# Running the first 48 tiles of an expert up-projection beside the choice of the experts

## The edit

The up-projection is cut into two linear stages, of 48 and of 80 tiles. The first runs right after the query projection, and the work of the choice is laid into its instruction streams by an object of the class `ExpertChoice`: TensorE makes the scores ahead of tile 0 and after it, and transposes the result after tile 47; VectorE does a few steps of the choice after every split, paced by an estimate of their columns from quarter 8 to quarter 168 of 192; the last sums of the softmax come after the last tile. The gelu of these tiles goes into the space of `gates`, and GpSimd copies it out to DRAM in 12 groups of 512 KB. Query, keys and the tensors of the choice lie in the part of `gates` that these tiles leave free. The dense gates are made as before. In the second stage GpSimd brings the saved gelu back, two tiles at a time, and VectorE multiplies each into its gates (class `Returned`) beside the other 80 tiles. Both stages are written out instead of looping. The class `Beside` has an empty method for each hook; `ModulationBeside`, used in the first block, keeps what it did. Nothing else is changed.

```diff
+EARLY_TILES = 48
...
-class ModulationBeside:
+class Beside:
...
+class ModulationBeside(Beside):
...
+    for at, layer in enumerate(layers):
+        layer.beside = beside if beside is not None and (beside.layers is None or at < beside.layers) else None
...
-                split_and_take(core, eng, make, take_of(layer), layer.rounds, layer.unroll, layer.quarters, layer.Q,
-                               follow, beside is not None)
+                make_layer = make
+                if make is make_lo and layer.beside is not None:
+                    def make_layer(core, dve, g, i, per, base):
+                        make_lo(core, dve, g, i, per, base)
+                        layer.beside.after_split(dve, i * per + g)
+                split_and_take(core, eng, make_layer, take_of(layer), layer.rounds, layer.unroll, layer.quarters, layer.Q,
+                               follow, layer.beside is not None)
                 if layer.steps and make is make_lo:
...
                         layer.shape(act, n, slots(layer, n, s)).then_inc(core.shaped, 1)
-                    if beside is not None:
+                    if layer.beside is not None:
                         at = layer.before + n * layer.turns
                         beside.scalar(act, range(at, at + layer.turns))
                 return take
+            if beside is not None:
+                beside.first_scalar(act)
             run(act, make_hi, source_of, take_of)
+            if beside is not None:
+                beside.last_scalar(act)
...
-                    if layer.shape is not None:
+                    if layer.shape is not None and layer.finish is not None:
                         dve.wait_ge(core.shaped, i * layer.unroll + (layer.S + s + 1))
                     elif layer.finish is not None:
                         dve.wait_ge(core.summed, i * layer.unroll + (layer.N + s + 3))
                     if layer.finish is not None:
                         layer.finish(dve, n, slots(layer, n, s))
+                    if layer.beside is not None:
+                        layer.beside.after_tile(dve, n)
                 return take
             run(dve, make_lo, source_of, take_of)
             if beside is not None:
-                beside.vector(dve)
+                beside.last_vector(dve)
...
-                        if beside is not None and (q + 1) * layer.turns % layer.quarters == 0:
+                        if layer.beside is not None and (q + 1) * layer.turns % layer.quarters == 0:
                             n = i * layer.unroll + s
                             beside.tensor(pe, layer.before + n * layer.turns + (q + 1) * layer.turns // layer.quarters - 1)
+            if beside is not None:
+                beside.first_tensor(pe)
             for layer in layers:
-                if beside is not None:
+                if layer.beside is not None:
                     for i in range(layer.rounds):
                         tiles(layer, i)
...
+class ExpertChoice(Beside):
+    def __init__(self, core, q, keys, turned, space, acts, saved, tiles, spare):
+        self.core, self.q, self.keys, self.turned, self.acts, self.saved, self.tiles = core, q, keys, turned, acts, saved, tiles
+        self.done = {n: core.sem(f"top_{n}") for n in ("scores", "copied", "shifted", "exp", "ready", "turned", "saved")}
+        self.shaped, self.quarters, self.steps, self.spent = core.shapes, 4 * (tiles - spare), None, 0
...
+    def issue(self, pool):
+        for g in range(self.tiles // 4):
+            pool.wait_ge(self.core.shaped, self.shaped + 4 * g + 4)
+            pool.dma_start(self.saved[g], self.acts[:, 4 * g:4 * g + 4, :]).then_inc(self.done["saved"], 16)
+        pool.wait_ge(self.done["saved"], 16 * (self.tiles // 4))
+    def scores(self, pe, t):
+        for a in range(2):
+            rows = slice(a * 64, a * 64 + 64)
+            for h in range(PEER_HEADS):
+                mm = pe.matmul(self.core.ps[:, 4 + 2 * a + h // 4, (h % 4) * P:(h % 4 + 1) * P],
+                               self.q[rows, h, t * P:(t + 1) * P], self.keys[rows, h, :], start=True, stop=True)
+            mm.then_inc(self.done["scores"], 1)
+    def first_tensor(self, pe):
+        self.scores(pe, 0)
+    def tensor(self, pe, t):
+        if t == 0:
+            pe.wait_ge(self.done["copied"], 2)
+            self.scores(pe, 1)
+        if t == self.tiles - 1:
+            for m in range(TT):
+                pe.wait_ge(self.done["ready"], m + 1)
+                for n in range(3):
+                    mm = pe.transpose(self.core.ps[:, 4 + m, n * P:(n + 1) * P],
+                                      self.chosen[:, m, n].rearrange("p h k -> p (h k)"), self.core.cst["ident"])
+                mm.then_inc(self.done["turned"], 1)
+    def copy_scores(self, act, t):
+        for a in range(2):
+            act.wait_ge(self.done["scores"], 2 * t + a + 1)
+            act.activation(self.sc[:, 2 * t + a].rearrange("p (b h) n -> p b (h n)", b=2),
+                           self.core.ps[:, 4 + 2 * a:6 + 2 * a, :], ACT.Copy).then_inc(self.done["copied"], 1)
+    def first_scalar(self, act):
+        self.copy_scores(act, 0)
+    def scalar(self, act, turns):
+        if 0 in turns:
+            self.copy_scores(act, 1)
+        if self.tiles - 2 in turns:
+            act.wait_ge(self.done["shifted"], 1)
+            act.activation(self.chosen[:, :, 2], self.chosen[:, :, 2], ACT.Exp).then_inc(self.done["exp"], 1)
+    def last_scalar(self, act):
+        for t in range(TT):
+            act.wait_ge(self.done["turned"], t + 1)
+            act.activation(self.turned[:, :, t * P:(t + 1) * P], self.core.ps[:, 4 + t, 0:3 * P].rearrange("p (n l) -> p n l", n=3),
+                           ACT.Copy)
+    def after_split(self, dve, q):
+        if self.steps is None:
+            self.steps = self.vector(dve)
+        over = min(q + 1, self.quarters) - self.FIRST
+        while self.spent * (self.quarters - self.FIRST) < over * self.COLUMNS:
+            self.spent += next(self.steps)
+    def last_vector(self, dve):
+        for _ in self.steps:
+            pass
+    FIRST = 2 * SLOTS
...
+    def vector(self, dve):
...
+        step = lambda ins: core.dve.step(dve, ins)
+        def top16(units, columns, src, values, index):
+            for lo in (0, 8):
+                for u in units:
+                    ins = dve.max(values(u)[:, lo:lo + 8], src(u))
+                    if u is units[-1]:
                         step(ins)
+                    yield columns
+                for u in units:
+                    ins = dve.max_index(index(u)[:, lo:lo + 8], values(u)[:, lo:lo + 8], src(u))
+                    if u is units[-1]:
                         step(ins)
+                    yield columns
+                if lo == 0:
+                    for u in units:
+                        ins = dve.match_replace(src(u), values(u)[:, 0:8], src(u), -3.0e38)
+                        if u is units[-1]:
                             step(ins)
...
+        dve.wait_ge(done["copied"], 4)
+        yield from top16([(j, h) for j in range(2 * TT) for h in range(PEER_HEADS)], 288,
+                         lambda u: sc[:, u[0], u[1], :], lambda u: val[:, u[0], u[1], :],
+                         lambda u: idx[:, u[0], u[1], :])
+        step(dve.tensor_copy(idf, idx))
+        yield 600
+        for t in range(TT):
+            pairs = cand[:, t].rearrange("p h (a b) -> p h a b", b=TOPK)
+            step(dve.tensor_tensor(pairs, spread(val[:, 2 * t], 3, TOPK), spread(val[:, 2 * t + 1], 2, TOPK), ALU.add))
+            yield 2200
+        yield from top16([(t, h) for t in range(TT) for h in range(PEER_HEADS)], 416,
+                         lambda u: cand[:, u[0], u[1], :], lambda u: best[:, u[0], u[1], :],
+                         lambda u: pos[:, u[0], u[1], :])
...
+        ins.then_inc(done["shifted"], 1)
+        yield 600
...
+            for a in range(2):
+                step(dve.tensor_tensor(pick, ranks, spread(halff[:, a, t], 3, TOPK), ALU.is_equal))
+                yield 2200
+                step(dve.tensor_tensor(pick, pick, spread(idf[:, 2 * t + a], 2, TOPK), ALU.mult))
+                yield 2200
+                step(dve.tensor_reduce(chosen[:, t, a], pick, AX_X, ALU.add))
+                yield 2200
+        dve.wait_ge(done["exp"], 1)
+        for t in range(TT):
+            step(dve.tensor_reduce(total[:, t], chosen[:, t, 2], AX_X, ALU.add))
+        step(dve.reciprocal(total, total))
+        for t in range(TT):
+            dve.tensor_tensor(chosen[:, t, 2], chosen[:, t, 2], spread(total[:, t], 2, TOPK),
+                              ALU.mult).then_inc(done["ready"], 1)
...
+class Returned(Beside):
+    layers = 1
+    def __init__(self, core, back, saved, acts, tiles, over):
+        self.core, self.back, self.saved, self.acts, self.tiles, self.over = core, back, saved, acts, tiles, over
+        self.landed = [core.sem(f"acts_landed{s}") for s in range(2)]
```

(168 more changed lines are left out.)

## What the kernel has to compute

```python
def peer(h, w_q, sub_keys, u_tab, v_tab):
    q = (h @ w_q).reshape(bsz, length, PEER_HEADS, 2, PEER_HALF)      # 8 heads
    s = jnp.einsum("blhsk,hsnk->blhsn", q, sub_keys)                  # 2 x 128 scores
    s1, i1 = lax.top_k(s[..., 0, :], PEER_TOPK)                       # 16 of 128
    s2, i2 = lax.top_k(s[..., 1, :], PEER_TOPK)
    cand_s = (s1[..., :, None] + s2[..., None, :]).reshape(..., 256)
    cand_i = (i1[..., :, None] * PEER_KEYS + i2[..., None, :]).reshape(..., 256)
    top_s, pos = lax.top_k(cand_s, PEER_TOPK)                         # 16 of 256
    idx = jnp.take_along_axis(cand_i, pos, axis=-1)
    g = jax.nn.softmax(top_s, axis=-1)
    ...
        u = jnp.take(u_tab, it, axis=0)
        act = jax.nn.gelu(jnp.einsum("td,tkd->tk", xt, u))
        v = jnp.take(v_tab, it, axis=0)
        return jnp.einsum("tk,tkd->td", gt * act, v)
```

## The kernel as it stood

| what | value |
|---|---|
| time, median of 3 runs | 4481.21 us (4480.1 to 4481.62) |
| the profiled execution: its own time, its span | 4479.16 us, 4477.3 us |
| mean granted TensorE clock over the span | 0.938 |
| busy: TensorE, VectorE, ScalarE, GpSimd | 3922.6 (88%), 2817.4 (63%), 2243.7 (50%), 153.4 us (3%) |
| weights of `w_u`: issues, size, median from issue to landing | 256 x 512 KB, 3.9 us |
| copies that GpSimd issues (`ada_ring`, in the first block) | 124 x 512 KB, 6.7 us |
| moved by DMA | 704.49 MB, mean 157 GB/s |

### One profiled run, no edit

One profiled execution on the slowest core, in us unless ns is written; L12 is line 12 of the kernel. 1 busy time (PEld: TensorE's weight loads), 2 busy tenths in 40 slices (PEclk: granted clock), 3 DMA queues, 4 the chain that ended last, 5 costly groups with the idle time before them and its releaser, 6 DMA issues. The chain is left out here.

```text
span 4477.3 us, 69547 instructions
## 1 busy us (share of the span) xinstructions
PE 3922.6 (88%) x21628; PEld 3233.3 (72%) x21628; DVE 2817.4 (63%) x5152; ACT 2243.7 (50%) x3939; POOL 153.4 (3%) x156
## 2 busy tenths in 40 slices
PE   6799968578999998959779999269999999999998
PEld 0467734567888887847567877158888888888887
DVE  0553435677776667578576557895666666666667
ACT  0442320244555554558444434077777776555554
POOL 3111100000000000002010000000000000000000
PEclk9899979888999999979889999589999999999999
DMA  9686710034565664520245535005666666656664
GB/s 332 236 310 241 254 41 0 1 118 150 188 190 189 188 189 148 181 52 1 78 157 168 180 113 170 21 0 165 189 189 188 189 190 187 189 188 189 189 190 160
DMA packets 199676, 704.49 MB, mean 157 GB/s; under 512 B 29687, under 2 KB 29720, under 8 KB 198808
## 3 DMA queue, kind: packets, MB, share of 16 engines
q1 hardware_dynamic: 181240, 633.41, 44.9%
q0 software_dynamic: 18336, 69.83, 4.2%
HBM read 701.06 MB, written 2.10 MB: 157 GB/s over the span
## 5 line engine op out<-in xcount | busy, mean ns | idle before, releaser
L201 DVE TENSOR_TENSOR weights_lo<-ring,weights_hi 128x512 fp32r<-128x512 f32 x2240 | 1512.8, 690 | 1003.5 <-ACT weights_hi L194 994.2
L194 ACT ACTIVATE weights_hi<-ring 128x512 fp32r<-128x512 f32 x2240 | 1393.1, 631 | 1357.2 <-PE ps L747 1302.2
L747 PE MATMUL ps<-expert_parts,weights_hi 128*128 128x512 f32 x4224 | 1456.1, 393 | 10.8 <-DVE expert_parts L707 7.3
L747 PE MATMUL ps<-expert_parts,weights_lo 128*128 128x256 f32 x4224 | 1140.5, 280 | 0.0
L747 PEld LDWEIGHTS ps<-expert_parts,weights_hi 128*128 128x128 f32 x4224 | 777.2, 188 | 170.6 <-issue 8.4
L747 PEld LDWEIGHTS ps<-expert_parts,weights_lo 128*128 128x128 f32 x4224 | 796.1, 188 | 22.0
L747 PE MATMUL ps<-mlp_parts,weights_hi 128*128 128x512 f32 x1024 | 353.6, 394 | 16.0 <-PEq L518 16.0
L747 PE MATMUL ps<-hidden,weights_hi 128*128 128x512 f32 x1024 | 351.2, 392 | 0.0
L747 PE MATMUL ps<-att_parts,weights_hi 128*128 128x512 f32 x768 | 271.0, 400 | 29.6 <-DVE att_parts L707 28.1
L747 PE MATMUL ps<-mlp_parts,weights_lo 128*128 128x256 f32 x1024 | 276.9, 281 | 0.0
L747 PE MATMUL ps<-h_parts,weights_hi 128*128 128x512 f32 x704 | 265.9, 406 | 11.8 <-DVE weights_lo L201 11.8
(11 more groups left out here) (441 smaller groups left out, 5005.9 us busy)
## 6 DMA issues: line engine op xcount, KB each, us to landing
ring<-in_w_mlp SPq DMA_DIRECT2D x256, 512.0 KB, 3.5
ring<-in_w_u SPq DMA_DIRECT2D x256, 512.0 KB, 3.9
ring<-in_w_v_tab SPq DMA_DIRECT2D x256, 512.0 KB, 4.2
ada_ring<-in_w_ada POOLq DMA_DIRECT2D x124, 512.0 KB, 6.7
ring<-in_w_mix SPq DMA_DIRECT2D x88, 512.0 KB, 5.4
ada_ring<-in_w_ada SPq DMA_DIRECT2D x68, 512.0 KB, 5.3
ring<-in_w_out SPq DMA_DIRECT2D x64, 512.0 KB, 3.6
ring<-in_w_in SPq DMA_DIRECT2D x48, 512.0 KB, 4.1
```

What stands on the lines that cost most here:

```text
L194: act.activation(core.hi[:, g % SLOTS], core.ring[:, slot, at:at + QUARTER], ACT.Copy).then_inc(core.rounded, 1)
L201: dve.tensor_tensor(core.lo[:, g % SLOTS], core.ring[:, slot, at:at + QUARTER], core.hi[:, g % SLOTS].bitcast(F32), ALU.subtract).then_inc ...
L747: mm = pe.matmul(out, part[:, g % SLOTS, k, :], moving, start=at == 0 and part is core.hi, stop=last and part is core.hi)
```

## Timing with the edit

Faster: a run takes 1.6% less time than it did.

The changed kernel takes 4407.79 us (median of 4 runs, 4405.89 to 4409.94) against 4480.66 us beside it: the ratio is 0.9838, 95% interval 0.9821 to 0.9855, a gain of 72.9 us (1.6%) where 91 us were forecast. The profiled execution took 4409.94 us against 4479.16 us.

The account below looks back on a forecast made before the run. The expert choice's 118.5 us without expert tiles, then TensorE in the up-projection, were taken as limits; VectorE decides how much gain stays. 4481 - 118 + 8 + 10 + 9 = 4390 us, range 4376 to 4412.

Parts of the forecast that it names:

- the choice of the experts would leave the path: Between query projection and gates: the change takes 118.5 us, in which no expert tile runs, off the path; gain about 100 us.
- it just fits: VectorE in 40 early tiles: 122 us tile work plus 99 us choice in 222 us of TensorE's time; 9 us allowed.
- The row that the forecast divided: Profile row of VectorE's busy time over 101 tiles, (265.9 + 41.8) / 101: 3.05 us per tile, in 5.54 us.
- The slower outcome that the forecast named: Early tiles: TensorE stands still for every step of the choice, 99 us come back, 4490 us; slower had chance 0.03.
- the scores and the handover: Start of the early tiles: about 8 us stay on the path, since the scores took 9 us at half the clock.
- The end: After tile 47: about 10 us while the last 512 KB of gelu reach DRAM and VectorE's last sums, transposes, copies go on.
- the chance of 0.95 for "faster": Whole kernel: probability 0.95 that the change makes it faster, against same 0.02 and slower 0.03.
- The gates stage: The gates after the choice: forecast to stay as they are.
- the late multiplications: VectorE's 48 multiplications of the early tiles, some 21 us, forecast to fall in its idle time, 133.8 us of waits for ScalarE.

Follow-up runs that it names:

- run 48: Not a run label: the words come from "TensorE could run 48 tiles", the early tiles of the up-projection in the changed kernel, which took 4407.79 us.

## Looking back

### Why the prediction was right, and where its sum was not

**What made the kernel faster.** It was forecast that the choice of the experts would leave the path because TensorE could run 48 tiles of the up-projection meanwhile. That holds and is the main cause. With the choice put back behind those tiles, and everything else as in the changed kernel, it took 4475.27 us; with the choice among them, 4407.79 us. The difference of 67.5 us fits the 100.7 us of path behind the tiles (106.6 us from the last addition to the gates against 5.95 us) less the 33.0 us by which the tiles grew longer, 67.7 us. That the two agree so closely is luck: the runs with the choice behind the tiles alone spread over 14 us, and the two profiled executions are 65.3 us apart. The cut of the up-projection and the trip of the gelu through DRAM are hidden: without a step of the choice among them the tiles ran at TensorE's 5.55 us, and with that the whole program was 5.8 us below the kernel before.

**The step that failed: "it just fits", 9 us.** The forecast added up VectorE's busy time, 122 us of tile work and 99 us of choice in 222 us of TensorE's time, and allowed 9 us for friction. The tiles lost 33.0 us. The mis-sized term is these 9 us and not the load, which fits: VectorE stood idle for 39 of 240 us. What slowed the tiles is a ring of two queues. ScalarE's queue has, after a tile, the gelu, which waits for VectorE's addition, and behind it the roundings of the next tile. VectorE's queue has the tile's splits (VectorE's part of each block of weights) and steps of the choice, then the addition, then a split that waits for the first of those roundings. Once VectorE runs late, ScalarE stands at the addition, the next roundings stand behind it, and VectorE idles about 1.0 us per tile (39 waits, 41.6 us, in 37 tiles). In a tile with one long step, 1.01 us of this wait, 2.86 us of splits and addition and 2.29 us of choice came to 6.16 us, measured, against TensorE's 5.55. With the mean share of the choice, 99 us over 40 tiles, the same sum is 6.35 us, an estimate that makes some 32 us over the 40 tiles, near the 33.0 us measured. The Trainium skill, PSUM — Partial Sum Buffer, section "Engine vs sequencer instructions", says that the queues of ScalarE and VectorE are strict first-in first-out; the trace agrees: four roundings (2.17 us in a row, so none of them had to wait for TensorE) follow right behind a gelu that had waited 5.41 us for the addition.

Cutting the ring on either side gave most or all of the loss back. With the steps of a tile moved behind its addition, into VectorE's idle time, the kernel took 4380.64 us; with ScalarE's gelu put off by two roundings and VectorE untouched, 4375.24 us, TensorE busy for 239.79 of 240 us. With the same choice spread over 60 tiles it took 4390.42 us. The row that the forecast divided, 3.05 us of VectorE per tile of 5.54 us, was right; all the time beside it was read as free for the choice. One part of it, the microsecond between addition and next split, is open only to work that is issued in that place. The slower outcome that the forecast named, TensorE standing still for every step of the choice (99 us), did not come: a third of that was lost.

**The handovers.** The stretch from the end of the query projection through tile 0 was forecast to cost 8 us for the scores and the handover; it cost 14.0: 10.5 us more than one tile up to the first addition (2810.38 to 2826.39 us, less 5.555) and 3.50 us for the second half of the scores. The 10.5 us are about 2.0 us of idle TensorE at the change of stage, 5.8 us for the first half of the scores and 2.5 us by which tile 0 is longer than a later tile. The forecast's 8 us were drawn from 9 us of scores at half the clock and so counted on a higher one; but the granted clock falls to 0.50 in the first half, as it did before the change, and the first products of tile 0 still run at that clock. The second half ran at 1.00, and even so the scores alone took 9.3 us. The end was forecast at 10 us and cost 5.95: the last copy to DRAM landed faster (median 3.9 us for these copies) than the 6.7 us of the copies in the first block, from which the term was taken. VectorE's last sums, the transposes and ScalarE's two copies were over at 3126.36 us, so this copy, issued at 3125.28 us, is what most likely holds the barrier until 3129: before the change, and with the choice behind the tiles, where no such copy is under way at that point, the gates begin 0.42 us after ScalarE's last copy, and here 2.89 us after it. No run moved the copy alone.

**The sum.** Forecast: 8 + 9 + 10 = 27 us left of the 118. Measured: 14.0 + 32.3 + 5.95 = 52.2 us (32.3 is 296.9 us less 47 x 5.555 and less the 3.50 us of scores). So 25 us more than forecast stayed on this stretch, and yet the whole came out only 18 us above the forecast of 4390 us. Of the 7 us between, about 3 us lie elsewhere in the two profiled executions, nearly 4 us are what the medians gain beyond them, and no run explains either; the dear beginning (6 us) and the cheap end (4 us) also offset each other in part. That the time came so near is in part luck. And the chance of 0.95 for "faster" holds for a gain clear of the noise; for a gain of 2% or more it would not, as this one is 1.6%. The gates stage kept its time (103 us before and after), and the late multiplications stayed hidden, as forecast: TensorE was busy for all of 3236 to 3672 us, nearly the whole of the second stage of the up-projection (columns: from and to, us, busy PE, PEld, DVE, ACT and POOL, granted clock, DMA share, GB/s):

```profile
3236.00:3400.00 164.00, 164.00 (x947) 144.19 (x946) 106.53 (x195) 91.50 (x176) 4.84 (x9) 1.00 0.67 203
3400.00:3672.00 272.00, 272.00 (x1568) 239.11 (x1568) 177.32 (x324) 152.38 (x294) 6.99 (x13) 1.00 0.67 203
```

### What to carry to other kernels

Before work is laid into an engine's idle time, ask which wait ends that idle time and whether the engine that ends it waits, earlier in its own queue, for the one that is to get the work: adding up busy times does not show such a ring. New work goes where the engine already waits (here behind the addition), or the other engine's dependent step (here the gelu) is moved behind the work that others need next. An idle share beside a bottleneck that has lost its full share, 39 us of VectorE beside 21.6 us of TensorE in 240 us here, is the sign to look for.

### What the runs showed of the hardware

The granted clock of TensorE fell in the scores although TensorE was busy: 1.00 before, 2.0 us of idle time at the change of stage, then matmuls of 64 rows by 128 columns, and tile 0 begins at half clock (2.4 GHz is the upper of the two levels, 1.2 the lower). The table by stretches, with the same columns:

```profile
2800.00:2809.00 9.00, 9.00 (x53) 7.70 (x51) 5.04 (x8) 4.16 (x8) 0.00 (x0) 1.00 0.59 176
2809.00:2811.00 2.00, 0.07 (x1) 0.00 (x0) 1.16 (x3) 0.90 (x2) 0.00 (x0) 1.00 0.00 0
2811.00:2814.00 3.00, 2.88 (x19) 2.91 (x20) 0.00 (x0) 0.00 (x0) 0.00 (x0) 0.63 0.51 143
2814.00:2817.00 3.00, 3.00 (x18) 2.78 (x14) 0.00 (x0) 1.02 (x1) 0.00 (x0) 0.50 0.52 206
2817.00:2820.00 3.00, 3.00 (x9) 2.59 (x10) 0.00 (x0) 1.08 (x2) 0.00 (x0) 0.50 0.00 0
2820.00:2823.00 3.00, 3.00 (x13) 2.55 (x12) 0.69 (x2) 1.20 (x2) 0.00 (x0) 0.66 0.00 0
2823.00:2826.00 3.00, 3.00 (x20) 2.54 (x20) 1.60 (x3) 1.52 (x3) 0.00 (x0) 1.00 0.29 66
```

The clock is below full from about 2812 to 2822 us. Tile 0 pays about 2.5 us for it: its products take from 2816.92 to 2825.01 us in the timeline, 8.1 us instead of 5.555.
